# First loads in another order, two weight units per state-space step, and the pool inputs in other PSUM banks

### Which function is being tuned?

```python
proj = rmsnorm(h, gain) @ w_in                 # pool_in, pool_gate, ssm_in, ssm_gate, 1024 each
# pooling: trailing mean over 2, 4, 8, 16 tokens per channel group, minus the token, @ w_pool
ya = pool_mixer(pool_in, w_pool, pool_scale) * silu(pool_gate)
# state space: 64 groups of 16 channels, 64 complex states each, a scan over the tokens
y  = c_re * s_re - c_im * s_im + d_skip * ssm_in
hg = gelu(y) @ w_glu
yb = hg[..., :1024] * sigmoid(hg[..., 1024:]) * silu(ssm_gate)
h  = h + concat(ya, yb) @ w_out
h  = h + (p @ w_ple) * sigmoid(h @ w_ple_gate)
```

### Which lines change?

Nothing is computed differently. Five things move.

- ACT issues quarter 0 of x, casts units 0 and 1, issues quarter 1, casts quarter 0, and then issues quarter 2, the constants and the positions; quarter 3 after units 2 and 3. The positions get another place in SBUF, since `att[:, 0:8192]` holds squares at that time.
- PE waits for the constants and `ready` after `first_pairs`. DVE makes `ident_b` and `mask_b` after `sum_squares`, and `trig_tables` runs there too, ahead of `rms("x0")`.
- `units_by` gives two units in each of the 16 steps, so the steps also hold the first round of `pi`.
- Rounds 1 to 3 of `pi` go to `s_ps`, `t_ps` and `o_ps`; DVE signals their reading with a new semaphore `pool_in`, for which `wp_product` waits. `pi` counts one round of `gemm_ps` instead of four.
- DVE's last gelu and its pool, scaling and silu work are ordered anew: eight gates are scaled in one lot, four each after `glu` rounds 0 and 1. ACT reads the gates back before its last gelu, and casts gelu's result after unit 14 of `pi` instead of after 16.

```diff
     add(("pg", 0), 16, 4)
-    add(("pi", 0), 16, 4)
+    add(("pi", 0), 16, 1)
     add(("glu", 0), 20, 8)
...
-        pos_i, turns, angle = att[:, 0:512].bitcast(I32), att[:, 512:1024], att[:, 1024:1536]
+        pos_i, angle, turns = att[:, 8192:8704].bitcast(I32), att[:, 8192:8704], att[:, 8704:9216]
         prob = [att[:, 0:1024], att[:, 1024:2048], att[:, 8192:9216]]
...
-            return 4 + min(28, 28 * (m + 1) // STEPS)
+            return 4 + 2 * (m + 1)
...
         pool_ready, pool_hi, pool_split = sem("pool_ready"), sem("pool_hi"), sem("pool_split")
+        pool_in = sem("pool_in")
         p_in, pt_tp, pt_hi, pt_ready = sem("p_in"), sem("pt_tp"), sem("pt_hi"), sem("pt_ready")
...
             x_load(0)
+            split_until(2)
+            x_load(1)
+            split_x0(0)
+            x_load(2)
             act.dma_start(cst[:, :], consts).then_inc(cst_in, 16)
-            x_load(1)
-            x_load(2)
+            param(pos_i, positions[0:1, :].broadcast_to([P, T]))
+            split_until(4)
             x_load(3)
-            split_until(2)
-            split_x0(0)
-            split_until(4)
             split_x0(1)
...
             root("x0")
-            param(pos_i, positions[0:1, :].broadcast_to([P, T]))
             assert n_par == N_PAR
...
                 nonlocal rounds_out
-                while 4 * rounds_out + 4 <= units:
+                while rounds_out < 8 and 4 * rounds_out + 4 <= units:
                     split_until(u0 + 4 * rounds_out + 4 + RING)
...
             gelu_square(6)
-            through(("pi", 0), 1)
+            through(("pi", 0), 5)
             gelu(6)
-            through(("pi", 0), 2)
-            gelu_square(7)
-            gelu(7)
+            through(("pi", 0), 6)
             act.wait_ge(gate_out, 16 * (SPILLED * LAYERS + 8))
-            act.wait_ge(gelu_done, 8)
             act.wait_ge(ssm_y, 2 * STEPS)
...
-            for r in range(4):
-                through(("pi", 0), 4 * r + 4)
-                for h in range(2 if r else 0):
-                    gate_tanh_step(4 * r - 4 + 2 * h)
-                    gate_tanh_step(4 * r - 3 + 2 * h)
-                    through(("pi", 0), min(16, 4 * r + 5 + h))
-                if r < 2:
-                    pool_split_hi(r)
-            act.wait_ge(mm_done, unit_end(("pi", 0), 16))
+            gelu_square(7)
+            gelu(7)
+            through(("pi", 0), 7)
+            pool_split_hi(0)
+            through(("pi", 0), 9)
+            pool_split_hi(1)
+            through(("pi", 0), 10)
+            gate_tanh_step(0)
+            gate_tanh_step(1)
+            through(("pi", 0), 12)
+            gate_tanh_step(2)
+            gate_tanh_step(3)
+            through(("pi", 0), 13)
+            gate_tanh_step(4)
+            gate_tanh_step(5)
+            through(("pi", 0), 14)
             for k in range(8):
                 act.activation(act_hi[:, k], tiles[:, 8 + k], ACT.Copy, scale=0.5).then_inc(hi_done, 1)
+            through(("pi", 0), 15)
+            gate_tanh_step(6)
+            gate_tanh_step(7)
+            through(("pi", 0), 16)
             through(("glu", 0), 1)
...
             pool_split_hi(3)
-            gate_tanh_step(12)
-            gate_tanh_step(13)
...
                     act.wait_ge(bank_taken[1], at[("glu", 0)][1] + r + 1)
+                else:
+                    act.wait_ge(pool_ready, 8)
                 act.activation(tanh2, gemm_ps[:, 0, :], ACT.Tanh, scale=0.5).then_inc(bank_taken[0], 1)
-                if r == 0:
-                    gate_tanh_step(14)
-                    gate_tanh_step(15)
+                if r < 4:
+                    gate_tanh_step(8 + 2 * r)
+                    gate_tanh_step(9 + 2 * r)
                 through(("glu", 0), last + 1)
...
             for kt in range(KT):
-                if kt == 4:
-                    dve.wait_ge(cst_in, 16)
-                    dve.tensor_copy(ident_b[:], ident)
-                    dve.tensor_copy(mask_b[:], cst[:, 384:512]).then_inc(ready, 1)
                 lo_part("x0", kt, C("pre", kt))
             sum_squares(0)
-            rms("x0")
+            dve.wait_ge(cst_in, 16)
+            dve.tensor_copy(ident_b[:], ident)
+            dve.tensor_copy(mask_b[:], cst[:, 384:512]).then_inc(ready, 1)
...
                 ts(C("neg_sink", 0, 32), C("sink", 0, 32), -1.0, None, ALU.mult)
+            trig_tables()
+            rms("x0")
...
                             .then_inc(rcol_done, 1)
-                        if l == 0:
-                            trig_tables()
...
                 state_step(m)
-            gelu_end(6)
-            gelu_in_y(7)
-            gelu(7)
-            gelu_end(7)
             def pool_split_lo(r):
...
                     round_done(("pi", 0), 4 * r + 3, f)
-                    take(f, tiles[:, GROUPS[r] * 2 + f])
+                    t = tiles[:, GROUPS[r] * 2 + f]
+                    if r == 0:
+                        take(f, t)
+                    else:
+                        tt(t, (s_ps, t_ps, o_ps)[r - 1][:, f, :], rstd[:], ALU.mult).then_inc(pool_in, 1)
+            def pool(r, f):
+                if r == 0:
+                    dve.wait_ge(bank_taken[f], at[("pi", 0)][1] + 2)
+                else:
+                    dve.wait_ge(pool_in, 2 * r + f - 1)
+                pool_tile(GROUPS[r] * 2 + f, 2 * r + f)
...
-            for r in range(4):
-                pool_round(r)
-                if r == 0:
-                    dve.wait_ge(gate_out, 16 * (SPILLED * LAYERS + 8))
-                for f in range(2):
-                    dve.wait_ge(bank_taken[f], at[("pi", 0)][1] + r + 2)
-                    pool_tile(GROUPS[r] * 2 + f, 2 * r + f)
-                    if r:
-                        silu_gate(4 * r - 4 + 2 * f)
-                        silu_gate(4 * r - 3 + 2 * f)
-                if r == 0:
-                    dve.wait_ge(gates_back, 16)
-                for nth in range(4 * r, 4 * r + 4):
+            def scale_gates(first, end):
+                for nth in range(first, end):
                     scale_gate(nth)
-                if r < 2:
-                    pool_split_lo(r)
+            def silu_gates(first):
+                silu_gate(first)
+                silu_gate(first + 1)
+            gelu_end(6)
+            pool_round(0)
+            dve.wait_ge(gate_out, 16 * (SPILLED * LAYERS + 8))
+            pool(0, 0)
+            gelu_in_y(7)
+            pool(0, 1)
+            gelu(7)
+            gelu_end(7)
+            pool_split_lo(0)
+            pool_round(1)
+            pool(1, 0)
+            pool(1, 1)
+            pool_split_lo(1)
+            dve.wait_ge(gates_back, 16)
+            scale_gates(0, 8)
+            silu_gates(0)
+            pool_round(2)
+            pool(2, 0)
+            silu_gates(2)
+            pool(2, 1)
+            silu_gates(4)
             for k in range(8):
...
                     ALU.subtract).then_inc(act_ready, 1)
+            pool_round(3)
+            pool(3, 0)
+            silu_gates(6)
+            pool(3, 1)
             pool_split_lo(2)
...
                 dve.wait_ge(bank_taken[1], r0 + r + 2)
+                if r == 0:
+                    scale_gates(8, 12)
+                    silu_gates(8)
+                elif r == 1:
+                    scale_gates(12, 16)
                 dve.wait_ge(g_ready, 9 + r)
...
                 if r < 2:
-                    silu_gate(12 + 2 * r)
-                    silu_gate(13 + 2 * r)
                     wp_out(2 + r)
+                if 1 <= r < 4:
+                    silu_gates(8 + 2 * r)
                 if r == 2:
...
             for l in range(LAYERS):
+                first_pairs(("cq", l), f"x{l}")
                 if l == 0:
...
                     pe.wait_ge(ready, 1)
-                first_pairs(("cq", l), f"x{l}")
                 u0 = at[("ckr", l)][0]
...
                 for n, u in enumerate(range(done, units_by(m))):
-                    one_pair(("sg" if u < 16 else "pg", 0), u % 16 // 4, u % 4)
+                    one_pair(("sg" if u < 16 else "pg" if u < 32 else "pi", 0), u % 16 // 4, u % 4)
                     if n == 0 and m + 1 < STEPS:
...
                     outputs_step(m - 1)
-            one_pair(("pi", 0), 0, 0)
-            one_pair(("pi", 0), 0, 1)
+            pe.wait_ge(bu_read, STEPS - 1)
+            one_pair(("pi", 0), 1, 0, ps=s_ps)
+            one_pair(("pi", 0), 1, 1, ps=s_ps)
             outputs_step(STEPS - 1)
-            one_pair(("pi", 0), 0, 2)
-            one_pair(("pi", 0), 0, 3)
-            pairs(("pi", 0), 4, first=1)
+            one_pair(("pi", 0), 1, 2, ps=s_ps)
+            one_pair(("pi", 0), 1, 3, ps=s_ps)
+            pe.wait_ge(bu_read, STEPS)
+            for j in range(4):
+                one_pair(("pi", 0), 2, j, ps=t_ps)
+            pe.wait_ge(gelu_done, 8)
+            for j in range(4):
+                one_pair(("pi", 0), 3, j, ps=o_ps)
             def wp_product(r):
...
```

(7 more changed lines are left out.)

### What does the profiler show before the change?

One profiled execution on the slowest core, in us unless ns is written; L12 is line 12 of the kernel. 1 busy time (PEld: TensorE's weight loads), 2 busy tenths in 40 slices (PEclk: granted clock), 3 DMA queues, 4 the chain that ended last, 5 costly groups with the idle time before them and its releaser, 6 DMA issues. The chain is left out here.

```text
span 2783.3 us, 34850 instructions
## 1 busy us (share of the span) xinstructions
PE 2665.5 (96%) x12650; PEld 2116.4 (76%) x12650; DVE 1430.9 (51%) x1962; ACT 939.6 (34%) x1898; POOL 1200.6 (43%) x860
## 2 busy tenths in 40 slices
PE   6999999999999899999999999899999989999997
PEld 5777887777788678787787778778666778788885
DVE  4544126549722735313745963286888793311524
ACT  4233213315522422321422642242455333322321
POOL 4453443442344445244244244444434455455542
PEclk9999999999999999999999999999999999999998
DMA  4332332231433243233223143242222323433331
GB/s 157 102 106 76 91 91 69 69 91 54 150 100 95 80 128 114 69 98 88 64 79 88 46 160 98 91 151 92 76 76 76 138 67 114 151 95 96 104 98 75
DMA packets 246200, 268.70 MB, mean 97 GB/s; under 512 B 20544, under 2 KB 237248, under 8 KB 243648
## 3 DMA queue, kind: packets, MB, share of 16 engines
q1 hardware_dynamic: 240512, 222.33, 26.8%
q10 hardware_dynamic: 5568, 44.74, 4.1%
HBM read 246.06 MB, written 20.97 MB: 96 GB/s over the span
## 5 line engine op out<-in xcount | busy, mean ns | idle before, releaser
L546 POOL TENSOR_TENSOR w_lo<-w_raw,w_hi 128x512 fp32r<-128x512 f32 x856 | 1200.4, 1426 | 1541.5 <-ACT w_hi L559 1541.4
L1756 PE MATMUL gemm_ps<-act_hi,w_hi 128*128 128x512 f32 x2816 | 1125.4, 400 | 65.4 <-DVE act_lo L998 23.5
L1757 PE MATMUL gemm_ps<-act_lo,w_hi 128*128 128x512 f32 x2816 | 1101.5, 391 | 0.0
L1758 PE MATMUL gemm_ps<-act_hi,w_lo 128*128 128x512 f32 x2816 | 1101.4, 391 | 0.0
L559 ACT CAST w_hi<-w_raw 128x512 fp32r<-128x512 f32 x856 | 486.6, 618 | 1364.1 <-PE gemm_ps L1758 1167.9
L1756 PEld LDWEIGHTS gemm_ps<-act_hi,w_hi 128*128 128x128 f32 x2816 | 531.5, 189 | 210.8 <-issue 77.4
L1758 PEld LDWEIGHTS gemm_ps<-act_hi,w_lo 128*128 128x128 f32 x2816 | 531.3, 189 | 113.2
L1757 PEld LDWEIGHTS gemm_ps<-act_lo,w_hi 128*128 128x128 f32 x2816 | 532.2, 189 | 110.2 <-issue 4.3
L990 DVE TENSOR_TENSOR tiles<-gemm_ps,rstd 128x512 f32<-128x512 f32 (+1 forms) x56 | 37.8, 688 | 263.9 <-PE gemm_ps L1758 260.2
L1398 DVE COPY tiles<-gemm_ps 128x512 f32 x28 | 19.4, 692 | 179.0 <-PE gemm_ps L1758 178.6
L1701 DVE TENSOR_TENSOR tiles<-gemm_ps,att 128x512 f32<-128x512 f32 x16 | 11.0, 690 | 141.6 <-PE gemm_ps L1758 141.6
(11 more groups left out here) (394 smaller groups left out, 3079.2 us busy)
## 6 DMA issues: line engine op xcount, KB each, us to landing
w_raw<-in_w_in_dram SPq DMA_DIRECT2D x248, 512.0 KB
w_raw<-in_w_out_dram SPq DMA_DIRECT2D x96, 512.0 KB
w_raw<-in_w_ple_gate_dram SPq DMA_DIRECT2D x32, 512.0 KB
gate_scratch<-att ACTq DMA_DIRECT2D x16, 512.0 KB, 2.6
x_scratch<-tiles ACTq DMA_DIRECT2D x4, 2048.0 KB, 8.3
att<-x_scratch ACTq DMA_DIRECT2D x2, 4096.0 KB, 13.1
w_raw<-in_w_glu_dram SPq DMA_DIRECT2D x32, 256.0 KB
tiles<-in_x_dram ACTq DMA_DIRECT2D x4, 1024.0 KB, 10.7
```

What stands on the lines that cost most here:

```text
L546: ins = pool.tensor_tensor(w_lo[:, s, k], w_raw[:, s, k], w_hi[:, s, k].bitcast(F32), ALU.subtract)
L1756: pe.matmul(ps, left_hi, right_hi, start=first, stop=False, skip_group_check=True)
L1757: pe.matmul(ps, left_hi, right_lo, start=False, stop=False, skip_group_check=True)
L1758: return pe.matmul(ps, left_lo, right_hi, start=False, stop=last, skip_group_check=True)
```

### What were the times without the change?

| what | us |
|---|---|
| median of 3 runs (2779.15 to 2784.64) | 2780.62 |
| the profiled execution | 2785.12 |
| its span | 2783.3 |
| PE busy | 2665.5 |
| POOL busy | 1200.6 |
| DVE busy | 1430.9 |
| ACT busy | 939.6 |

### What happened to the run time?

Run time went down by 1.5%.

The changed kernel takes 2739.5 us in the median of 4 runs (2736.7 to 2740.7), against 2781.8 of the kernel before (2779.2 to 2784.6, 4 runs). The ratio is 0.9848, 95% interval 0.9836 to 0.9859: 42.3 us, 1.5% faster. The forecast was 2735.5 with a range of 2728 to 2750, so the time lies in the range, 4 us above the forecast. The profiled execution took 2740.65 us with a span of 2738.9; the profiled one of before took 2785.1, so by the two traces the gain is 44.5.

What follows compares the result with a forecast made beforehand. TensorE, 96% busy, was taken as the bound, so only its waits and the lower clock behind them could be won. Gains 9.3 + 8.6 + 27.2 = 45.1 us gave 2735.5 us, range 2728 to 2750.

Steps and rivals of the forecast that it cites:

- A: Whole kernel: the summed gains hold, 45.1 us, giving 2735.5 us with its own range 2730 to 2741; chance 0.64.
- part 1: Start of the kernel: moved wait for constants and new load order let PE start at about 11.8; gain 9.3 us.
- part 3: State-space steps: two units in every step, 255.2 us instead of 249.0, 6.2 more for four units more.
- Rival E: Start: the order of loads brings nothing because unit 1 lands late again; start gain 3.0, 2742 us; chance 0.06.
- Costed at nothing: Start: x quarters 1 to 3 issued behind ACT's casts have 1 to 2 us to spare, so no cost.
- Part 2: Lambda matmul: trig_tables done earlier removes PE's 5.8 us wait and 2.8 us of slow matmuls; gain 8.6 us.
- Rival D: trig_tables late in its new place, ending at 71.5, delays rms("x0") and PE by 6 us: 2742; chance 0.07.
- Rival B: State-space steps stay bound by ACT and DVE; odd steps stall 1.5 to 2 us: 2749; chance 0.12.
- F: State-space steps: all 15 outputs_steps wait 2.5 plus 1.5 us and eat the gain: 2788, slower; chance 0.02.
- Part 4: Pool inputs and glu round 0: 85.6 us including 1.0 of wait, instead of 119.0; gain 33.4 us.
- Rival C: Pool stage: DVE 4 to 6 us late, one stall of 5 us before glu or w_pool 2: 2742; chance 0.08.

Runs made afterwards that it cites:

- wait alone: Kernel before with only PE's wait for constants moved behind first_pairs and the casts of ident_b and mask_b behind sum_squares; old load order: 2781.75 us, ratio 0.9998.
- the part alone: Kernel before with only the new start: wait and casts moved, x's quarters and constants issued behind casts: 2776.67 us, ratio 0.9982.
- third experiment: Kernel before with only trig_tables moved between sum_squares and the norm of x, positions issued behind x's first quarter of casts: 2773.46 us, ratio 0.9968.
- experiments 9 and 10: Two kernels: experiment 9, and the changed kernel with one more DVE operation in each of the 16 state-space steps; the latter 2752.06 us, ratio 0.9899.
- experiment 9: Changed kernel with ACT's gate copies and their store put ahead of the trig in odd state-space steps: 2781.5 us, ratio 0.9999 to the kernel before.
- experiments 5 and 8: Two kernels: experiment 5, and the changed kernel with one pi unit before outputs_step(14) and act_lo ahead of half the scalings; the latter 2736.19 us.
- experiment 5: Changed kernel with all 16 gates scaled at once ahead of round 2, none in the glu loop: 2744.99 us, ratio 0.9864 to the kernel before.

### Why was the prediction right, and where its terms were off?

**What bounds the kernel, and the sum.** PE's waits named with their releasers were what could be won: 45.1 forecast, 44.5 by the traces, 42.3 by the medians. A held. For the profiled execution the forecast was 2740, and it took 2740.65. Of the 4 us at the median 3.4 come from the offset that I took over from before: there the median lay 4.5 us below the profiled execution, here 1.1. That the sum came so close is in part luck: part 1 fell 2.05 us short, part 3 cost 2.1 less than forecast, and the two cancel.

**Part 1: 9.3 forecast, 7.25 measured; the mis-sized terms are the start of PE (11.8, it was 12.77) and the clock behind it.** Unit 1's cast at 8.89 instead of 8.4 is half of the first. The other half: I let `act_lo` of tile 0 take its short form, 0.6 to 1.0; it took 1.87 beside POOL's split of unit 1, as in before, and ended behind that split. The second term I had not written at all: I took the number of slow matmuls as unchanged. It was 12 against 7, 1.1 us. The other kernels with the new start and no small matmuls show 8 to 12, the only other one with the old start 6, and the one with the wait alone 12. So a part of it scatters with the execution and a part may belong to the earlier start; the runs don't part the two. By medians the part alone gave 5.0 (2.5 to 7.5). Rival E, the whole gain only 3.0, is what the kernel with the wait alone shows (2.4 at the first matmul): the order of loads carried the rest. "Costed at nothing" for the moved quarters was right by 1.8 us, and no more: 2.44 us earlier PE waited 0.65 for `w_lo`.

**Part 2: 8.6 forecast, 8.8 measured.** Both terms held, 5.8 of wait and 14 x 0.2 of clock. The cover was thicker than counted, 5.3 us and not 1.5: the tables ended 1.7 earlier than forecast (62.6, not 64.3), and the reciprocal, tied to PE, came 2.1 later (67.95, not 65.8). Rival D had no place. A pair of durations like the one that I cited for it is there again, on other lines: in the tables of the third experiment an operation with one input (there L1197) took 1.40 at 60.09, beside POOL, and 0.43 at 64.96, and one with two inputs (L1194) 1.76 at 54.91, beside POOL, and 0.69 at 62.78, when POOL's split was over. The Trainium skill ("GPSIMD Engine Reference", 8. Key points) says that GpSimd shares its SBUF interfaces with VectorE. The trace agrees, and POOL is slowed as well as DVE: its halves took 2.33 beside `sum_squares` and 1.25 at 9.59, and that is what capped the start.

**Part 3: 6.2 more forecast, 4.1 measured.** 15.76 a step, 1.14 (0.6 forecast) at the first outputs step, 3.01 (3.02) at the last. The mis-sized term is the 2.5 us for odd steps: they had no wait at all. I had carried a 4.30 of DVE over from step 13 of before, where ACT's `turns` came late; here, behind the first two steps, DVE waited for `turns` 1.44 us once and 0.32 five times. Rival B did not come. How near it stood, experiments 9 and 10 show: the loop had some 0.20 us of reserve per step, and with ACT's copies ahead of its trig the kernel loses 42 us, not B's 14, with no more work on any engine. F's price (2788) was near what that kernel showed (2781.5), with waits of 0.4 to 3.6 us in 9 of its `outputs_step`s.

**Part 4: 85.6 forecast, 86.1 measured.** E, the end of `outputs_step(14)`, was at 2171.9. `act_lo` began at E+68.3 and `glu` was not held; the wait before `w_pool` 2 was 1.5 instead of 1.0. One term was mis-sized without cost: I gave each of the eight tiles of `act_lo` 0.6, and five took 1.77. The last one ended at E+78.7, when PE wanted it at E+79; that it made no wait is luck. The order of DVE's work does pay here: scaling all gates ahead costs 5.5 us, instead of the 9.2 that my list gives to eight scalings. Rival C did not come.

### What carries over to other kernels?

The wait that a profile names at the start is worth only what separates it from the next late thing; follow the chain down, moving loads and clock included. Before moving an instruction past another on its engine, ask what the moved one itself waits for: 1.06 us of copies that wait for PE cost 42 us ahead of work that doesn't. And where DVE is busy 79.3 of 84.6 us, as in the pool stage here, another order only moved PE's waits from one place to the next; whether less work on DVE would gain there was not tried.

### What did the runs show of the hardware that I had not expected?

**The clock scatters between executions whose stretch is the same.** From PE's wait at 707.5 to the next at 890.1 the change needs 182.6 us and the kernel with all gates scaled at once 180.35 (706.71 to 887.06), with the same work and nearly the same waits of PE (one of 0.76 more in the second, two of 0.24 and 0.23 in the first). Their windows from 707 to 733, the change first:

```profile
707.00:733.00 26.00, 24.68 (x124) 19.50 (x125) 20.02 (x30) 13.01 (x23) 3.59 (x4) 0.93 0.38 137
```

```profile
707.00:733.00 26.00, 25.24 (x137) 20.54 (x135) 21.76 (x32) 13.02 (x23) 5.88 (x5) 1.00 0.50 182
```

After the same wait of 2.3 us, which ended at 707.50 and 706.71, the clock was 0.93 in the one and 1.00 in the other. At the first wait of the state steps the two kernels of experiments 5 and 8, changed only behind it, lead the change by 5.1 and 3.7 us, and that of experiment 9 by 0.2. It isn't a matter of the kernel either: the four executions of experiment 5 lie between 2739.9 and 2745.5, and the profiled one is the fastest. A single profile therefore doesn't carry a statement of 2 us across a stall; equal ends around the edited stretch do.

**Useless matmuls bring the clock up as real ones do.** Behind 40 matmuls of 128 columns the real ones ran 0.227 apart from 12.9 us on; without them, starting at 12.77, the first 12 ran 0.43 apart. So it was not the time since the start that held them. In the state-space steps waits of 0.43 us every 16.3 us left the clock at 1.00; 15 waits of 0.4 to 3.6 us in 291.6 us went with 0.93.
